# Two decoder blocks: 14 conditioning loads are made once per stream instead of once for both

### What is the reference?

```python
for l in range(DEPTH_2):
    mod = (jax.nn.silu(c) @ ada_w[l] + ada_b[l])[:, None, :]
    sh1, sc1, g1, sh2, sc2, g2 = jnp.split(mod, 6, axis=-1)
    modc = jax.nn.silu(c_ctx) @ ada_w[l] + ada_b[l]
    shc1, scc1, gc1, shc2, scc2, gc2 = jnp.split(modc, 6, axis=-1)
    h = modulate(rms_norm(x, mix_pre_g[l]), sh1, sc1)
    hc = modulate(rms_norm(xc, mix_pre_g[l]), shc1, scc1)
    ...   # mixer: attention, gated MLP, 31-tap convolution, merged
    x = x + g1 * rms_norm(y, mix_post_g[l])
    h2 = modulate(rms_norm(x, ffn_pre_g[l]), sh2, sc2)
    x = x + g2 * rms_norm(sq_relu_mlp(h2, w_ff1[l], w_ff2[l]), ffn_post_g[l])
    if not last:
        ...   # the same for xc, with shc1 ... gc2
```

### What was edited?

14 row blocks of the first layer (rows 34 to 47: part of the feed-forward's scale, and its gain) are loaded twice: once with the product for the context's vector in jobs 65 to 78, once with the product for x's vector in jobs 84 to 95. The places of the other blocks are moved too. x's scales and gain for the feed-forward, and the norm and transposes that use them, move to the last two jobs of the context's feed-forward, `f2[6]` and `f2[7]` (102 and 103). In the diff a place is (job, unit, how many units later the second vector's product comes).

```diff
--- before.py
+++ after.py
@@ -33,9 +33,12 @@
 ON_DVE = ((0, 1, 2), (4, 5))
 RING, LEAD = 5, 2
 C2W = 60
-COND_AT = (((2, 3, 0), (3, 3, 1), (4, 3, 1), (5, 2, 0), (6, 3, 0), (7, 3, 0), (8, 2, 0), (9, 3, 1), (13, 3, 1), (14, 2, 1), (15, 2, 1), (16, 1, 1), (17, 0, 1), (19, 0, 0), (20, 2, 1), (22, 2, 1), (24, 2, 1), (26, 2, 1), (28, 1, 1), (29, 1, 1), (30, 2, 1), (34, 1, 1), (35, 0, 1), (36, 2, 0), (38, 1, 1), (39, 2, 1), (40, 2, 1), (42, 3, 0), (43, 3, 1), (44, 2, 1), (45, 3, 0), (53, 1, 0), (54, 1, 0), (55, 1, 0), (56, 2, 0), (61, 3, 0), (63, 3, 0), (64, 2, 1), (68, 3, 0), (69, 3, 0), (70, 3, 0), (72, 1, 0), (73, 3, 0), (75, 0, 1), (76, 0, 1), (78, 1, 0), (79, 1, 0), (80, 1, 0)),
-           ((85, 1, 1), (87, 1, 0), (88, 3, 1), (91, 1, 0), (92, 0, 0), (93, 0, 0), (94, 1, 1), (95, 1, 1), (96, 0, 0), (97, 0, 0), (98, 1, 1), (99, 1, 1), (100, 0, 0), (101, 0, 0), (102, 1, 1), (103, 1, 1)),
-           ((105, 0, 0), (106, 0, 0), (107, 0, 0), (108, 2, 0), (109, 1, 0), (110, 0, 0), (111, 0, 0), (112, 2, 0), (113, 1, 0), (114, 0, 0), (115, 0, 0), (116, 0, 0), (117, 0, 0), (118, 0, 0), (118, 3, 0), (119, 2, 0), (121, 0, 0), (121, 3, 0), (122, 3, 0), (123, 3, 0), (126, 1, 0), (127, 0, 0), (127, 3, 0), (128, 3, 0), (129, 3, 0), (130, 3, 0), (131, 3, 0), (133, 1, 0), (134, 1, 0), (136, 1, 0), (137, 1, 0), (138, 1, 0)))
+COND_AT = ((0, 0, "xc", ((2, 3, 0), (3, 3, 1), (4, 3, 1), (5, 2, 0), (6, 3, 0), (7, 3, 0), (8, 2, 0), (9, 3, 1), (13, 3, 1), (14, 2, 1), (15, 3, 0), (20, 2, 1), (22, 2, 1), (24, 2, 1), (26, 2, 1), (28, 1, 1), (29, 1, 1), (30, 2, 1), (34, 1, 1), (35, 1, 1), (38, 1, 1), (39, 2, 1), (40, 1, 1), (42, 3, 0))),
+           (0, 24, "xc", ((43, 3, 1), (44, 3, 0), (46, 1, 0), (48, 3, 0), (53, 1, 0), (54, 1, 0), (55, 1, 0), (56, 2, 0), (63, 2, 1), (64, 2, 1))),
+           (0, 34, "c", ((65, 3, 0), (68, 3, 0), (69, 3, 0), (70, 1, 0), (70, 3, 0), (71, 1, 0), (71, 3, 0), (72, 1, 0), (73, 1, 0), (73, 3, 0), (75, 1, 0), (75, 3, 0), (76, 1, 0), (78, 1, 0))),
+           (0, 34, "x", ((84, 0, 0), (84, 2, 0), (86, 1, 0), (86, 3, 0), (87, 1, 0), (87, 3, 0), (89, 0, 0), (90, 3, 0), (91, 1, 0), (92, 0, 0), (93, 0, 0), (94, 1, 0), (95, 0, 0), (95, 2, 0))),
+           (1, 0, "xc", ((96, 0, 0), (97, 0, 0), (98, 1, 1), (99, 1, 1), (100, 0, 0), (101, 0, 0), (102, 1, 1), (103, 1, 1), (104, 0, 0), (104, 3, 1), (106, 0, 0), (107, 0, 0), (108, 2, 1), (109, 1, 1), (110, 0, 0), (111, 0, 0))),
+           (1, 16, "x", ((112, 2, 0), (113, 0, 0), (113, 2, 0), (114, 0, 0), (115, 0, 0), (116, 0, 0), (117, 0, 0), (118, 0, 0), (118, 3, 0), (119, 2, 0), (120, 1, 0), (121, 0, 0), (121, 3, 0), (122, 3, 0), (123, 1, 0), (123, 3, 0), (126, 1, 0), (126, 3, 0), (127, 3, 0), (128, 1, 0), (128, 3, 0), (129, 1, 0), (129, 3, 0), (130, 1, 0), (130, 3, 0), (131, 1, 0), (131, 3, 0), (132, 3, 0), (133, 1, 0), (133, 3, 0), (134, 1, 0), (136, 1, 0))))
 EPS = 1e-6
 ROOT = D ** -0.5
 NEG = -1e30
@@ -457,15 +460,17 @@
     tab = put(first[0], 0, "tab", l=0, s="x")
 
     J, _, wo = mixer(0, "x", t_next, (2, 1, 0), tab, first=first)
-    mod(J["gate4"], 0, 0, "ffn", "c", "x")
-    mod(J["gate4"], 0, 0, "ffn gain", "c", "x")
+    mod(J["gate4"], 0, 0, "ffn", "c")
+    mod(J["gate4"], 0, 0, "ffn gain", "c")
     t_c = prenorm(wo[0], 1, wo[1], 1, 0, "c", 1, "qT", 0, po=po_m)
     f10 = job("relu2", "ff10", 0, "W", 0, c=0, out=1)
     po_x = put(f10, 0, "po", res="x", wait=wo[1])
     wo[1].then.append(po_x)
     put(f10, 0, "gb", src=("grow", 0, "c", 1))
     f1, f2 = mlp_jobs(0, "c", t_c, (0, 1, 1), f10)
-    t_x = prenorm(f2[0], 1, f2[1], 1, 0, "x", 1, "Yc", 2, po=po_x)
+    mod(f2[6], 0, 0, "ffn", "x")
+    mod(f2[6], 0, 0, "ffn gain", "x")
+    t_x = prenorm(f2[6], 1, f2[7], 1, 0, "x", 1, "Yc", 2, po=po_x)
     last_f2 = f2[-1]
 
     po_c = Step("po", res="c", wait=last_f2)
@@ -495,17 +500,15 @@
     tail = [Step("po", res="x", wait=f2[-1])]
 
 
-    places = [at for part in COND_AT for at in part]
-    assert places == sorted(places) and len(places) == LAYERS * 6 * KT
-    for i, (j, q, later) in enumerate(places):
-        l, r = i // (6 * KT), i % (6 * KT)
-        p = Step("ada", l=l, r=r, v=0)
-        p.lead = LEAD + 1
-        jobs[j].aux[q].append(p)
-        if l == 0 or r < 2 * KT:
-            p.then = [Step("ada2", of=p, l=l, r=r, v=1)]
-            u = 4 * j + q + later
-            jobs[u // NQ].aux[u % NQ] += p.then
+    for l, r0, streams, places in COND_AT:
+        for r, (j, q, later) in enumerate(places, r0):
+            p = Step("ada", l=l, r=r, v="xc".index(streams[0]))
+            p.lead = LEAD + 1
+            jobs[j].aux[q].append(p)
+            if len(streams) > 1:
+                p.then = [Step("ada2", of=p, l=l, r=r, v="xc".index(streams[1]))]
+                u = 4 * j + q + later
+                jobs[u // NQ].aux[u % NQ] += p.then
 
     count = {}
     frees = dict(cp="cp_done", q="q_cp", kv="kv_cp", res="res_done", gelu="ge_out", glu_a="gl_a", glu_g="gl_th",
@@ -541,12 +544,12 @@
                     bank[b] = ("t_lo", p, 4, b + 1)
             elif k in ("ada", "ada2"):
                 p.sums = count["sums"] = count.get("sums", 0) + 1
-                sums_of[p.l, p.r] = p.sums
+                sums_of[p.l, p.r, "xc"[p.v]] = p.sums
             elif k == "mod":
                 name, p.first_r, p.units_done = {"mix": ("mod_c", 0, 2 * KT), "mix gain": ("mod_g", 2 * KT, 3 * KT),
                                                  "ffn": ("mod_c", 3 * KT, 5 * KT), "ffn gain": ("mod_g", 5 * KT, 6 * KT)}[p.part]
                 p.k = count[name] = count.get(name, 0) + 1
-                p.sums = sums_of[p.l, p.units_done - 1]
+                p.sums = sums_of[p.l, p.units_done - 1, p.s]
                 if name == "mod_c":
                     mod_of[p.l, p.s, int(p.part == "ffn")] = p
             elif k == "pn_stat":
```

### What did one profiled run look like?

How to read it: one execution, slowest core, us unless ns; L and a number is a source line. 1 busy time by engine, 2 the same in 40 slices (tenths; PEclk the granted TensorE clock), 3 DMA queues, 4 the chain that set the end, 5 groups by cost and what they waited for, 6 DMA issues and landing times.

```text
span 2064.4 us, 29592 instructions
## 1 busy us (share of the span) xinstructions
PE 1984.6 (96%) x11317; PEld 1695.7 (82%) x11317; DVE 1658.4 (80%) x2488; ACT 1114.6 (54%) x1529; POOL 123.6 (6%) x233
## 2 busy tenths in 40 slices
PE   7999989999989999999999999999999999998998
PEld 6877889988878778888777888888888887787886
DVE  5888678778979987888987788877878889875665
ACT  5555455455664365566436654554665764365553
POOL 3000000000004000001300000000000013000000
PEclk9999999999999999999999999999999999999999
DMA  8646466677666656556656667777766566554653
GB/s 265 194 124 207 162 196 199 195 240 240 190 153 185 206 182 208 179 153 189 200 167 200 213 223 237 236 244 234 242 213 201 159 186 207 189 179 133 206 182 123
DMA packets 196718, 404.65 MB, mean 196 GB/s; under 512 B 15816, under 2 KB 18068, under 8 KB 196577
## 3 DMA queue, kind: packets, MB, share of 16 engines
q1 hardware_dynamic: 187888, 387.50, 59.7%
q0 software_dynamic: 8688, 15.25, 2.6%
HBM read 396.74 MB, written 1.10 MB: 193 GB/s over the span
## 4 chain that ended last, share of the span: by engine, by line
PE 65%; issue 12%; DVE 12%; ACT 7%; DMA 2%; POOL 0%; DVEq 0%; POOLq 0%; ACTq 0%
PE gps L1204 12%; PE gps L1205 11%; PE gps L1206 11%; PE gps L1228 5%; PE gps L1211 5%; PE gps L1213 5%; PE gps L1212 5%; DVE wlo L2136 3%; PE gps L1230 3%; ACT whi L1601 2%; PE aps L1140 2%; DVE Yc L1952 2%; PE gps L1188 1%; PE aps L986 1%; PE aps L1112 1%
## 5 line engine op out<-in xcount | busy, mean ns | idle before, releaser
L2136 DVE TENSOR_TENSOR wlo<-raw,whi 128x1024 fp32r<-128x1024 f32 (+1 forms) x648 | 760.2, 1185 | 255.3 <-ACT whi L1601 252.5
L1601 ACT ACTIVATE whi<-raw 128x1024 fp32r<-128x1024 f32 (+1 forms) x648 | 660.4, 1027 | 535.6 <-PE gps L1206 379.3
L1204 PE MATMUL gps<-whi,both 128*128 128x512 f32 x1624 | 649.2, 400 | 8.0 <-DVE wlo L2136 7.7
L1205 PE MATMUL gps<-wlo,both 128*128 128x512 f32 x1624 | 634.5, 391 | 0.0
L1206 PE MATMUL gps<-whi,both 128*128 128x512 f32 x1624 | 634.4, 391 | 0.0
L1204 PEld LDWEIGHTS gps<-whi,both 128*128 128x128 f32 x1624 | 306.2, 189 | 81.0 <-DVE wlo L2136 12.8
L1206 PEld LDWEIGHTS gps<-whi,both 128*128 128x128 f32 x1624 | 305.8, 188 | 65.3
L1205 PEld LDWEIGHTS gps<-wlo,both 128*128 128x128 f32 x1624 | 306.1, 188 | 60.8
L1211 PE MATMUL gps<-both,whi 128*128 128x256 f32 x960 | 276.0, 287 | 1.5 <-DVE wlo L2136 1.5
L1212 PE MATMUL gps<-both,whi 128*128 128x256 f32 x960 | 271.5, 283 | 0.0
L1213 PE MATMUL gps<-both,wlo 128*128 128x256 f32 x960 | 271.5, 283 | 0.0
(11 more groups left out here) (310 smaller groups left out, 1744.5 us busy)
## 6 DMA issues: line engine op xcount, KB each, us to landing
raw<-w_in SPq DMA_DIRECT2D x232, 512.0 KB, 4.3
raw<-w_ff SPq DMA_DIRECT2D x192, 512.0 KB, 4.6
raw<-ada_wT SPq DMA_DIRECT2D x96, 512.0 KB, 4.4
raw<-w_attn_o SPq DMA_DIRECT2D x24, 512.0 KB, 4.0
raw<-w_gmlp_o SPq DMA_DIRECT2D x24, 512.0 KB, 3.7
raw<-w_conv_o SPq DMA_DIRECT2D x24, 512.0 KB, 4.3
raw<-w_out SPq DMA_DIRECT2D x24, 512.0 KB, 4.5
raw<-w_gate SPq DMA_DIRECT2D x20, 512.0 KB, 4.5
```

The costliest lines, as they stand in the source:

```text
L1204: mm(om, ah, whi[:, q, i, :], start=first, stop=False)
L1205: mm(om, ah, wlo[:, q, i, :], start=False, stop=False)
L1601: A_(part(whi, jb, q), raw_part(jb, q), ACT.Copy).then_inc(hi_done[q], 1)
L2136: tt(part(wlo, jb, q), raw_part(jb, q), f32(part(whi, jb, q)), ALU.subtract).then_inc(lo_done[q], 1)
```

### What were the times without the change?

| | |
|---|---|
| time, median of 3 runs | 2065.82 us (2062.09 to 2067.65) |
| profiled execution: time, span | 2066.25 us, 2064.4 us |
| TensorE matmul busy | 1984.6 us (96%) |
| VectorE busy | 1658.4 us (80%) |
| ScalarE busy | 1114.6 us (54%) |
| GpSimd busy | 123.6 us (6%) |
| granted TensorE clock, mean | 0.991 |
| read from HBM | 396.74 MB (193 GB/s over the span) |
| chain that ended last | PE 65%, issue 12%, DVE 12%, ACT 7%, DMA 2% |

### What happened to the run time?

The edit cost 0.66% of the run time.

The changed kernel takes 2076.66 us (median of 5; 2074.85 to 2081.71), the kernel before 2064.38 us in the same comparison. The ratio is 1.0066, 95% interval 1.005 to 1.0081: slower by about 12 us.

The account below looks back on a forecast made before the run. TensorE was taken to bound the kernel, with conditioning work showing only where late VectorE splits starve it. The terms -3 + 1 + 3 + 2 gave +3 us, so 2068.5 us, range 2059 to 2078.

Parts of the forecast that it names:

- The mechanism: End of the context's feed-forward: GpSimd waits 11.19 us for x's gain write before the norm's root, so VectorE makes no splits.
- the price of that wait: End of the context's feed-forward: VectorE splits nothing for an estimated 12 us, gaps of 9.2 cost nothing; TensorE stalls +3 us.
- The crowding: Last two jobs of the context's feed-forward: x's norm and transposes now crowd them, about +2 us.
- The relief: First block and x's mixer: about 14 products, 17 us of VectorE, leave; -3 us, as TensorE's loss in x's mixer bounds it.
- The second layer's mixer: Second layer's mixer: 6 products are added where VectorE is at about nine tenths, +1 us.

Follow-up runs that it names:

- late norm alone: Kernel before with its own places and loads, only x's scales, gain, norm and transposes moved to the context's feed-forward's last two jobs: 2071.99 us, ratio 1.004.
- six kernels with the new places: Changed kernel (2076.66 us) and its variants: gain earlier (2068.83), that with single loads (2072.13), norm and gain earlier (2062.65), wait at read-back (2067.97), one pair moved (2075.08).

### Why was the prediction wrong: the right wait, priced too low?

The forecast was +3 us, with no change as the likeliest outcome (0.55) and slower at 0.27; the kernel came out 12.3 us slower (2076.66 against 2064.38). The change is slower because x's norm before the feed-forward moved to the last two jobs of the context's feed-forward, one unit behind the write of x's gain. The 14 added loads aren't what makes it slower: with all of them kept, and the gain moved to job 96 and the norm and transposes to jobs 98 and 99, the kernel took 2062.65 us, ratio 0.9994 (0.9982 to 1.0005) to the kernel before, as against 2076.66 us (1.005 to 1.0081). So against that earlier place the late one costs 14.0 us.

Of those 14.0 us, 8.7 are GpSimd's wait for the gain's write: with that wait moved to the read-back and nothing else changed, the kernel took 2067.97 us. The other 5.3 us (2067.97 to 2062.65) went when norm, transposes and gain also left the last two jobs. By the traces they are crowding there: two normalising products and the low parts of four transposes stand on VectorE in the jobs that also have two accumulations, gains and a residual addition. VectorE isn't alone in it: in the changed kernel ScalarE, which scales the transposes, is busy 9.46 of the 10 us from 1320, and VectorE waits for it 2.6 us in four waits.

Point by point:

- **The mechanism was foreseen.** The forecast saw that GpSimd would wait some 11 us for the gain's write ahead of the root, and that the norm and transposes would crowd the last jobs. The trace after has the wait of GpSimd at 10.11 us, that of VectorE at 10.40 us.
- **The step that failed most is the price of that wait: 3 us forecast, 8.7 us measured.** I held VectorE's pause of an estimated 12 us against a gap of 9.2 us between splits that had cost nothing, and took the difference. The pause was 14.7 us. Nor was it paid once. TensorE stood 3.9 us for the norm's product, then 3.0 us and 3.3 us for split weights, 19 and 32 us after the first stand's end: the split weights that the pause had used up were not made good meanwhile, with VectorE busy 9.84 of the 10 us from 1340. At each of the three the granted clock fell to about 0.5, the lower level (1.2 GHz):

```profile
1308.00:1312.00 4.00, 0.37 (x2) 0.00 (x0) 0.52 (x1) 0.00 (x0) 0.71 (x1) 0.80 0.22 59
1312.00:1316.00 4.00, 3.71 (x17) 3.34 (x18) 3.96 (x6) 0.00 (x0) 0.00 (x0) 0.50 0.03 8
1316.00:1319.00 3.00, 3.00 (x12) 2.43 (x12) 2.93 (x6) 0.58 (x2) 0.00 (x0) 0.80 0.52 146
...
1331.00:1334.50 3.50, 3.50 (x17) 3.50 (x18) 3.43 (x6) 0.56 (x2) 0.00 (x0) 0.53 0.37 102
...
1344.50:1348.00 3.50, 3.44 (x11) 2.95 (x12) 3.43 (x5) 0.93 (x1) 0.00 (x0) 0.51 0.84 262
```

  That makes about 6 us of lost rate beside 10.2 us of standing; with about 1.9 us for the transposes that moved here it comes to about the 17.9 us that the kernel falls back between jobs 96 and 108. The Trainium skill, page "TensorE: Matmul & The Clock Gate", Part 1, says that the clock has these two states and that the slow one is the idle state; the rows agree (about 0.5 at the three stands, 1.00 in the 10 us ahead of them). The forecast had no term for the clock.
- **The crowding was forecast at 2 us and measured 5.3 us**, for the same reasons: in the kernel without the wait TensorE still stood 3.9 us for split weights (VectorE busy 9.72 of the 10 us from 1330), and the clock fell again (0.66 over those 10 us).
- **The relief was forecast at -3 us and isn't to be found.** By the places in the diff the first block and x's mixer lost 12 VectorE products (8 and 4; the forecast counted 14). But at job 82 the changed kernel is 4.12 us ahead of the profiled execution before, and a kernel with the old places up to there is 4.50 us ahead: that lead is the spread between executions. In x's mixer VectorE was busy 2.6 us less in 60, and TensorE 57.56 us instead of 57.69. Of TensorE's waits from about 800 to 1130 us, 2.4 us end on steps of ScalarE before and after, and those on splits are 0.9 us before and 1.0 us after. Busy VectorE time was taken for TensorE's wait. By one run a denser packing than the old one costs time: with the 14 products for x put back into jobs 65 to 78, a kernel that had its gain made early went from 2068.83 to 2072.13 us (their intervals overlap a little).
- **What was won nobody had forecast**: 4.6 us between jobs 82 and 96, where the norm and the gain's write stood before. It comes with the moved norm, for the kernel before with the late norm alone has it too (-4.50 to -9.08 us). I had booked the norm's new place as a cost alone. Some of it is work that only moved: TensorE's transposes alone are about 1.9 us, and they come back behind job 96. Without this gain the forecast would have missed by more.
- **The second layer's mixer, forecast at +1 us** with VectorE taken to be at nine tenths (it was at 0.82, 138.66 of 170 us), shows 2.7 us in one place, jobs 130 and 131 (9.08 to 11.82 us late). All six kernels with the new places lose 2.6 to 4.7 us there, and the one with the old places nothing. The trace names a late load of weights, issued at 1646.9 us just behind another gain's write (1644.84): ScalarE waits 2.48 us for it, and TensorE 2.64 us for the step of ScalarE behind it. The six have this wait of ScalarE at 2.4 to 2.9 us, the late norm alone at 0.3. The products and loads placed there weren't moved alone, so this is a reading of traces.

```profile
1658.37 1.06 ACT L1604 ACTIVATE whi<-raw 128x1024 fp32r<-128x1024 f32 x1 [2.48 <-DMA raw<-w_in]
```

Against the kernel before, whose norm stood in jobs 90 and 91, the late norm alone, with the old places and loads, cost 7.8 us (2071.99 against 2064.18; ratio 1.0025 to 1.0055) of the 12.3 (1.005 to 1.0081). The other 4.5 us, a difference that these intervals leave uncertain, come with the new places and the added loads together. The 2.7 us in jobs 130 and 131 are part of them by the traces; moving one pair of products out of job 104 gave 2075.08 us, which can't be told from the changed kernel. Which of the other moved products takes the rest stays open, and so does whether the loads have a share in it.

### To carry to other kernels

Here a wait for a DMA in GpSimd's program held the norm's root behind it for 10.11 us, and through it VectorE and TensorE. Before a small step is moved, look at what the engine that serves it does just before, and put the wait at the reader. The Trainium skill, page "DMA: Bandwidth & Descriptors", section "Rules for kernel authors", says the same (issue early, wait late); here it was worth 8.7 us. When an engine that feeds the bottleneck is at nine tenths, price a pause as the stall, plus the stalls while it catches up, plus the time at the lower clock: here a first stand of 3.9 us became 10.2 us in three, and with the clock about 16.

### What did the runs show of the hardware?

- The gain's write moves 4 KB and takes 10.3 us from issue to landing (median of 6), while loads of 512 KB of the conditioning matrix take 4.4 us. Its destination in DRAM is strided (neighbouring elements of a row of `modc` lie 128 elements apart). The Trainium skill, page "DMA: Bandwidth & Descriptors", section "Rules for kernel authors", says that a non-contiguous last dimension becomes one descriptor per element; no run here has the write in another form, so that this is why it takes so long isn't shown.
- Loads beside the write come late. With the write in job 98 the four loads issued in the 8 us behind it landed 9.9 to 11.7 us after their issue; in the same trace from 1200 to 1250 us the median is 4.7 (next two lines, from the answers on `raw`). The late loads follow the write: with it in job 96 they took 9.7 to 12.9 us, with it in job 102 11.9 to 12.1. With the write in job 98, ScalarE waited 10.1 us in five waits for weights, and the kernel lost 2.9 us by job 100.

```profile
DMA to landing us min/median/max: 9.9/11.3/11.7
DMA to landing us min/median/max: 3.5/4.7/5.5
```

- Three stands of TensorE of 3.9, 3.0 and 3.3 us came with about 7, 3.4 and 3.4 us at half the clock, the first of these beginning some 2 us before its stand ended. In the changed kernel the rate lost with TensorE at work was about 6 us beside 10.2 us of standing.
